# Both mixer halves of a layer in one block, four wide spatial matmuls, and layers written out

## The chip, the cores and the metric

One NeuronCore of a Trainium2 chip runs the whole program. The metric is the device time of one execution in microseconds (us). The engines are PE (TensorE: matmuls; PEld is its weight load), DVE (VectorE), ACT (ScalarE), POOL (GpSimd) and SP (SyncE, which here only issues DMAs).

## The reference, cut to what matters

The program is a decoder trunk of two layers on 1024 tokens of width 1024 in float32.

```python
for l in range(DEPTH):                                  # 2 layers
    h = rms_norm(x, attn_norm[l])
    proj = h @ w_in[l]                                  # columns split among three kinds of heads
    q, k, v, g_out, gk_low, u, vg, x_in, b_gate, c_gate = jnp.split(proj, split_points, axis=-1)
    o_gla = gla_mixer(q, k, v, g_out, gk_low, ...)      # gated linear attention, state carried over chunks of 64
    o_gmlp = gmlp_mixer(u, vg, ...)                     # u * (W_spatial @ normed(v) + b), chunks of 128, 4 heads of 64
    o_conv = conv_mixer(x_in, b_gate, c_gate, ...)      # causal convolution of 3 taps
    x = x + jnp.concatenate([o_gla, o_gmlp, o_conv], axis=-1) @ w_out[l]
    h = rms_norm(x, ffn_norm[l]).reshape(B * S, D)
    x = x + hier_moe(h, ...)                            # 32 experts, two for each token
return rms_norm(x, final_norm)
```

The spatial part of the gMLP heads is `mixed = einsum('hts,bnshd->bnthd', w, v32)`: for each of 4 heads one 128x128 matrix is applied to every chunk of 128 tokens, 64 columns each.

## The kernel before, in words

A layer is two calls of `mixer_half` (512 tokens each, four tiles of 128), then `moe` (routing, then blocks of 128 rows through the experts) and `combine`. The calls stand in two hardware loops at the end of `build`: `for L` over the layers (line 1585) and `for half` over the halves (line 1586), so each engine runs the same code again with L and half in registers. Each call ends in `phase` (line 98): the engines' programs stand in a `Block`, and behind it comes a barrier of all engines (lines 100 and 103), with which the semaphores are cleared.

Within a mixer half the order is written out by hand, one program for each engine, joined by semaphores:

- ACT and DVE scale the four X tiles by their row's factor into `xn` (lines 558 and 657, one tile on ACT and three on DVE). PE transposes `xn` with 32 matmuls against the identity, four into each of the eight PSUM banks (line 388). ACT writes each bank, scaled, to `hT_hi` (line 563), and DVE writes the remainder to `hT_lo` (line 661).
- The projection then runs in 72 weight chunks of 128 rows: groups gk_u, qk, v, g, vg, conv0, conv1 (56 chunks of `w_in`) and out0, out1 (16 chunks of `w_out`, on the mixed result `mT_hi`/`mT_lo`). Each product is three matmuls, high by high, high by low, low by high (line 534). A chunk of out0 or out1 is 12 matmuls with 512 columns. A chunk is loaded by SP (line 326, four raw buffers), rounded by ACT to `w_hi` (line 554, by the helper `high_to`), and POOL makes `w_lo` (line 353); five split buffers stand between these and PE.
- The projection's tiles rotate over banks 0 to 5 (`RING`). Banks 6 and 7 serve the small steps, which the table `between` puts ahead of certain chunks: transposes, the attention's matmuls, `spatial_mix` ahead of conv1's chunk 6, `um_transpose` ahead of the third chunk of out0. The lists `order6` and `order7` number the uses of these banks, and each use waits until the one ahead of it has been read.
- `V` and `GG` (values and gates of the attention) lie in the memory of `xn`.
- At the end DVE adds out0's and out1's tiles to X (line 798).
- `spatial_mix` (line 476) runs one matmul of 64 columns for each tile and head, 16 in all. For float32 operands the trace has two records for each matmul that is no transpose, so 16 are 32 records.

Of the kernel before, what the change touches and what calls it, by code (L numbers as in the profile page):

```python
# [12 lines left out]

# [13 lines left out]
P = 128  # L27
# [21 lines left out]
def build(nc, x, attn_norm, w_in, w_gk_up, b_gk, gla_norm, gmlp_norm, w_spatial, b_spatial, w_conv,  # L49
# [22 lines left out]
    with ExitStack() as whole:  # L72
        def sb(name, shape, dt=F32, ctx=whole):
            return ctx.enter_context(nc.sbuf_tensor(name, shape, dt))
# [19 lines left out]
        last_pair = sb("last_pair", [P, 1], I32)  # L94

# [39 lines left out]
        with ExitStack() as ctx:  # L135
            s_x = [ctx.enter_context(nc.semaphore(f"x_loaded{j}")) for j in range(NT)]
            s_pool = ctx.enter_context(nc.semaphore("pool_step"))
            s_sumsq, s_mean = (ctx.enter_context(nc.semaphore(n)) for n in ("sumsq0", "mean_square0"))
# [50 lines left out]
        def mixer_half(L, half):  # L189
            with ExitStack() as ctx:  # L190
                RAW, SPLIT = 4, 5
                ON_ACT = 1
# [40 lines left out]
                def sem(name):  # L233
                    sems.append(ctx.enter_context(nc.semaphore(name)))
# [5 lines left out]
                def rstd_of(i):  # L240
                    return row_rstd[:, bass.ds(half * HT_ + i, 1)]
# [34 lines left out]
                bank_of = lambda tile: banks[tile % RING]  # L276
# [4 lines left out]

                per_tile = [f"{n}{i}" for i in range(HT_) for n in ("sc", "kv", "o")]
                order6 = ["hT6", "glT", "gk1", "kd0"] + per_tile + ["ogT0", "ogT2", "mix0", "umT0"]
                order7 = ["hT7", "gk0", "kd1"] + per_tile + ["ogT1", "ogT3", "mix1", "umT1"]

                def tile_done(eng, name, j):

                    if j == tiles_of[name] - 1:
                        eng.wait_ge(chunk_used, KT * (group_no[name] + 1))
                    else:  # L290
                        eng.wait_ge(tile_ready, first_tile[name] - group_no[name] + j + 1)

                def tile_read(eng, name, j):

                    t = first_tile[name] + j
                    eng.wait_ge(bank_read[t % RING], t // RING + 2)

                def mixer_read(eng, b, use):

                    eng.wait_ge(bank_read[b], (order6 if b == 6 else order7).index(use) + 1)  # L300
# [14 lines left out]
                def mixer(block):  # L315
                    @block.sync
                    def _(sp):
                        sp.dma_start(gain_col[:], attn_norm[bass.ds(L, 1)].rearrange("a p k -> (a p) k")
                                     ).then_inc(param["gain"], 16)
                        for n, (name, kind, k, ncols) in enumerate(chunks):  # L320
# [23 lines left out]
                    def _(pool):  # L344
                        g = nc.gpsimd

                        def split(n):

                            ncols = chunks[n][3]
# [12 lines left out]
                        for n in range(SPLIT, len(chunks)):  # L362
                            if (chunks[n][0], chunks[n][2]) == ("conv0", 4):
                                pool.wait_ge(head_ms, 1)
                                g.tensor_tensor(hr[:], hs[:], minus_half[:, 0:HT_ * GLA_HEADS],
                                                ALU.pow).then_inc(head_rstd, 1)
                            if (chunks[n][0], chunks[n][2]) == ("conv0", 6):
                                pool.wait_ge(vg_ms, 1)
# [5 lines left out]
                    def _(pe):  # L374
                        mm, tr = nc.tensor.matmul, nc.tensor.transpose

                        def claim(b, name):

                            uses = (order6 if b == 6 else order7).index(name)
                            if uses:  # L380
                                pe.wait_ge(bank_read[b], uses)


                        pe.wait_ge(xn_act, ON_ACT)
                        pe.wait_ge(xn_dve, HT_ - ON_ACT)
                        for k in range(KT):
                            for i in range(HT_):
                                ins = tr(banks[k][:, i * P:(i + 1) * P], xn[:, i, k * P:(k + 1) * P], ident[:])
                            ins.then_inc(hT_tr, 1)

                        def gl_transpose():
                            claim(6, "glT")
                            pe.wait_ge(gl_ready, HT_)
# [4 lines left out]
                        def gate_logits():  # L398
                            pe.wait_ge(param["gk"], 32)
                            mixer_read(pe, 6, "glT")  # L400
                            for f in range(2):
                                claim(7 - f, f"gk{f}")
# [3 lines left out]
                        def kd_transpose():  # L406
                            pe.wait_ge(gated, 3)
                            for b in range(2):
                                claim(6 + b, f"kd{b}")
# [7 lines left out]
                        def score_tile(i):  # L417

                            toks = slice(i * P, (i + 1) * P)
                            claim(6, f"sc{i}")  # L420
                            claim(7, f"sc{i}")
# [6 lines left out]
                        def kv_tile(i):  # L428

                            claim(6, f"kv{i}")  # L430
                            claim(7, f"kv{i}")
                            mixer_read(pe, 6 + i // 2, f"kd{i // 2}")
                            tile_read(pe, "v", i)
# [9 lines left out]
                        def out_tile(i):  # L443

                            claim(6, f"o{i}")
                            claim(7, f"o{i}")
# [12 lines left out]
                        def og_transpose(h):  # L459
                            if h == 0:  # L460
                                pe.wait_ge(og_ready, HT_)
                            claim(6 + h % 2, f"ogT{h}")
# [4 lines left out]
                        def spatial_mix():  # L467
                            pe.wait_ge(sp_masked, 1)
                            pe.wait_ge(vg_normed, 1)
                            for i in range(HT_):  # L470
# [7 lines left out]
                                if i % 2:  # L478
                                    ins.then_inc(mixed, 1)

                        def um_transpose():
                            for b in range(2):
                                mixer_read(pe, 6 + b, f"mix{b}")
                            for f in range(2):
                                claim(6 + f, f"umT{f}")
# [7 lines left out]
                        for h in range(GLA_HEADS):  # L493
                            between[("conv1", h + 1)] = lambda h=h: og_transpose(h)
                        gla_slots = [("g", k) for k in range(KT)] + [("vg", k) for k in (1, 3, 5, 7)]
                        gla_steps = [(f, i) for i in range(HT_) for f in (score_tile, kv_tile, out_tile)]
                        for slot, (f, i) in zip(gla_slots, gla_steps):
                            between[slot] = lambda f=f, i=i: f(i)

                        n = 0  # L500
                        for name, kind, tiles, ncols in GROUPS:
                            src_hi, src_lo = (mT_hi, mT_lo) if name.startswith("out") else (hT_hi, hT_lo)
                            for kk in range(KT):
                                k = OUT_K[kk] if name.startswith("out") else kk
                                if (name, kk) in between:
                                    between[(name, kk)]()
                                pe.wait_ge(w_lo_ready, n + 1)
                                if name == "gk_u":
                                    pe.wait_ge(bank_read[kk], 1)
                                if name == "out0":  # L510
                                    if k < 4:
                                        mixer_read(pe, 6 + k % 2, f"ogT{k}")
                                    elif k < 6:
                                        mixer_read(pe, 2 + k, f"umT{k - 4}")
                                    else:
                                        pe.wait_ge(conv_split, k - 5)
                                hi, lo = w_hi[:, n % SPLIT, :], w_lo[:, n % SPLIT, :]
                                for j in range(tiles):
                                    tile = first_tile[name] + j
                                    if kk == 0:  # L520
                                        pe.wait_ge(bank_read[tile % RING], tile // RING + 1)
                                    dst = bank_of(tile)
# [18 lines left out]
                    def _(act):  # L541
                        link = chain(act, act_step)
                        a = nc.scalar.activation
                        at = lambda name, k: KT * group_no[name] + k
                        emitted = [0]

                        def high_to(name, k):

                            for n in range(emitted[0], at(name, k) + 1):
# [3 lines left out]
                                ncols = chunks[n][3]  # L553
# [3 lines left out]
                        for i in range(ON_ACT):  # L557
                            a(xn[:, i, :], x_tile(i), ACT.Copy, scale=rstd_of(i)).then_inc(xn_act, 1)
                        high_to("gk_u", RAW - 1)
                        act.wait_ge(param["gain"], 16)  # L560
                        for k in range(KT):
                            act.wait_ge(hT_tr, k + 1)
                            a(hT_hi[:, k, :], banks[k][:], ACT.Copy, scale=gain_col[:, k:k + 1]).then_inc(hT_hi_ready, 1)
                            if k == KT // 2:
                                high_to("gk_u", SPLIT - 1)

                        def tile_out(dst, name, j, func, cols=slice(0, BANK)):

                            t = first_tile[name] + j
                            a(dst, bank_of(t)[:, cols], func).then_inc(bank_read[t % RING], 1)  # L570

                        high_to("qk", 2)
                        for i in range(HT_):
                            tile_done(act, "gk_u", i)
# [1050 lines left out]
```

## Time and profile before

| what | value |
|---|---|
| median of 3 runs | 1724.1 us (1721.08 to 1729.14) |
| the profiled execution, its own time | 1718.4 us |
| its span | 1716.6 us |
| mean granted TensorE clock | 0.94 of full speed |
| PE busy | 1499.3 us (87%) |
| DVE busy | 1020.2 us (59%) |
| ACT busy | 881.9 us (51%) |
| POOL busy | 616.0 us (36%) |

All times in the trace are microseconds from the start of the span. A row of the timeline gives start, duration, engine, line, operation, what is written <- what is read, the shape, how many instructions were merged, and in brackets how long the engine had been idle and what released it; "q" behind an engine's name is its sequencer. The ends of matmuls are modelled, so on PE the distance from start to start counts, not the duration. In the order of time the span holds setup (0 to 18), the mixer halves of layer 0 (18 to 432), its experts and combine (to 855), the halves of layer 1 (859 to 1280), its experts and combine (to 1698), and the final norm.

### The profile page before, as it was taken

To read this page: it belongs to the slowest core of one execution; us is meant where nothing else is said; L and a number is where in the kernel's file an instruction comes from. 1 tells how busy PE (TensorE), PEld (TensorE's weight loads), DVE (VectorE), ACT (ScalarE), POOL (GpSimd) and SP (SyncE) were. 2 spreads that over 40 slices of the span, in tenths; PEclk is the share of its full clock that TensorE was granted. 3 is DMA by queue.
4 is the path that set the end of the run, shared out by engine and by line. 5 is a ranking of instruction groups with operands and counts; after the bars stand their busy time and mean duration, and the time that the engine had idled before them with its cause. 6 is when DMAs were issued, how large, how long until landed. Compare 5 with 4: busy or idle time off the path is not lost. (4 is left out here: it accounts for less than half of the span.)

```text
span 1716.6 us, 24433 instructions
## 1 busy us (share of the span) xinstructions
PE 1499.3 (87%) x7654; PEld 1208.0 (70%) x7654; DVE 1020.2 (59%) x1451; ACT 881.9 (51%) x1391; POOL 616.0 (36%) x472
## 2 busy tenths in 40 slices
PE   5999989999659999999199998999995899999960
PEld 4777878778348877777087887878872688777750
DVE  1225223261879999998532351223428899999956
ACT  6523244232348787777254332533322788777842
POOL 4526435263213422232044343544432234322310
PEclk9999999999869999999589999999997899999985
DMA  5313233131469999996543221432215899999937
GB/s 177 96 48 91 68 102 85 50 89 56 188 241 350 379 376 367 348 365 230 205 111 86 55 76 62 111 83 56 83 52 228 282 367 367 366 372 378 372 136 282
DMA packets 141848, 336.26 MB, mean 196 GB/s; under 512 B 29712, under 2 KB 63056, under 8 KB 133584
## 3 DMA queue, kind: packets, MB, share of 16 engines
q1 hardware_dynamic: 122768, 301.70, 50.8%
q0 software_dynamic: 19008, 33.60, 5.3%
q8 instruction: 46, 0.75, 0.2%
q14 instruction: 26, 0.21, 0.0%
HBM read 324.72 MB, written 46.14 MB: 216 GB/s over the span
## 5 line engine op out<-in xcount | busy, mean ns | idle before, releaser
L353 POOL TENSOR_TENSOR w_lo<-w_raw,w_hi 128x512 fp32r<-128x512 f32 (+3 forms) x288 | 346.7, 1220 | 441.4 <-ACT w_hi L554 441.0
L1405 DVE TENSOR_TENSOR gu_lo<-R_gu,gu_hi 128x1024 fp32r<-128x1024 f32 x256 | 298.8, 1217 | 25.0 <-ACT gu_hi L1343 24.7
L1343 ACT ACTIVATE gu_hi<-R_gu 128x1024 fp32r<-128x1024 f32 x256 | 253.7, 1054 | 89.6 <-DMA R_gu<-in_w_up_dram 54.2
L554 ACT ACTIVATE w_hi<-w_raw 128x512 fp32r<-128x512 f32 (+3 forms) x288 | 156.8, 561 | 232.2 <-PE bank L534 202.4
L1474 PE MATMUL bank<-gu_hi,xT_hi 128*128 128x512 f32 x512 | 208.8, 408 | 12.4 <-DVE xT_lo L1411 12.1
L1276 POOL DMA_INDIRECT XB<-h_rows,idx_in x68 | 108.5, 1595 | 287.1 <-PE bank L1464 260.4
L1476 PE MATMUL bank<-gu_hi,xT_lo 128*128 128x512 f32 x512 | 202.4, 395 | 0.0
L1475 PE MATMUL bank<-gu_lo,xT_hi 128*128 128x512 f32 x512 | 201.7, 394 | 0.0
L534 PE MATMUL bank<-w_hi,hT_hi 128*128 128x512 f32 (+2 forms) x512 | 179.2, 350 | 0.0
L534 PE MATMUL bank<-w_lo,hT_hi 128*128 128x512 f32 (+2 forms) x512 | 173.1, 338 | 0.0
L534 PE MATMUL bank<-w_hi,hT_lo 128*128 128x512 f32 (+2 forms) x512 | 173.0, 338 | 0.0
L1301 POOL DMA_INDIRECT y_rows<-YB,idx_out x64 | 96.2, 1504 | 193.5 <-DVE YB L1452 186.2
L1405 DVE TENSOR_TENSOR dn_lo<-R_dn,dn_hi 128x1024 fp32r<-128x1024 f32 x128 | 150.9, 1219 | 8.0 <-ACT dn_hi L1343 7.5
L534 PE MATMUL bank<-hT_hi,w_hi 128*128 128x512 f32 x320 | 129.6, 405 | 0.0
L1343 ACT ACTIVATE dn_hi<-R_dn 128x1024 fp32r<-128x1024 f32 x128 | 128.4, 1057 | 0.0
L1474 PEld LDWEIGHTS bank<-gu_hi,xT_hi 128*128 128x128 f32 x512 | 97.4, 190 | 41.5 <-issue 18.9
L534 PE MATMUL bank<-hT_hi,w_lo 128*128 128x512 f32 x320 | 126.4, 395 | 0.0
L534 PE MATMUL bank<-hT_lo,w_hi 128*128 128x512 f32 x320 | 126.2, 394 | 0.0
L1476 PEld LDWEIGHTS bank<-gu_hi,xT_lo 128*128 128x128 f32 x512 | 97.4, 190 | 21.4
L1503 PE MATMUL bank<-dn_hi,hbT_hi 128*128 128x512 f32 x256 | 106.4, 416 | 6.1 <-DVE dn_lo L1405 6.1
L1475 PEld LDWEIGHTS bank<-gu_lo,xT_hi 128*128 128x128 f32 x512 | 97.6, 191 | 18.8
L534 PEld LDWEIGHTS bank<-w_hi,hT_hi 128*128 128x128 f32 x512 | 96.6, 189 | 17.5 <-issue 5.5
(235 smaller groups left out, 2770.8 us busy)
## 6 DMA issues: line engine op xcount, KB each, us to landing
R_gu<-in_w_gate_dram SPq DMA_DIRECT2D x128, 512.0 KB, 6.2
R_gu<-in_w_up_dram SPq DMA_DIRECT2D x128, 512.0 KB, 14.9
R_dn<-in_w_down_dram SPq DMA_DIRECT2D x64, 1024.0 KB, 14.4
w_raw<-in_w_in_dram SPq DMA_DIRECT2D x96, 256.0 KB, 2.8
w_raw<-in_w_out_dram SPq DMA_DIRECT2D x64, 256.0 KB, 2.8
YT<-y_rows SPq DMA_DIRECT2D x32, 512.0 KB, 7.8
w_raw<-in_w_in_dram SPq DMA_DIRECT2D x64, 192.0 KB, 2.6
h_rows<-Hr SPq DMA_DIRECT2D x16, 512.0 KB, 3.0
```

The costliest lines, as they stand in the source:

```text
L353: g.tensor_tensor(w_lo[:, n % SPLIT, 0:ncols], raw, hi.bitcast(F32), ALU.subtract).then_inc(w_lo_ready, 1)
L534: ins = mm(dst, a, b, start=(kk == 0 and m == 0), stop=(kk == KT - 1 and m == 2))
L554: a(w_hi[:, n % SPLIT, 0:ncols], w_raw[:, n % RAW, 0:ncols], ACT.Copy).then_inc(w_hi_ready, 1)
L1276: g.indirect_dma_start(out=XB[s][:], out_offset=None, in_=h_dram[:, :], in_offset=bass.IndirectOffsetOnAxis(ap=idx_in[s][:, 0:1], axis=0), ...
L1301: g.indirect_dma_start(out=y_dram[:, :], out_offset=bass.IndirectOffsetOnAxis(ap=idx_out[s][:, 0:1], axis=0), in_=YB[s][:], in_offset=None ...
L1343: a(hi, raw, ACT.Copy).then_inc(unit_hi[u], 1)
L1405: v.tensor_tensor(lo, raw, hi.bitcast(F32), ALU.subtract).then_inc(unit_lo[u], 1)
L1474: mm(bk_gu[s][:], xT_hi[:, k, :], gu_hi[s][:, k, :], start=first, stop=False)
L1475: mm(bk_gu[s][:], xT_hi[:, k, :], gu_lo[s][:, k, :], start=False, stop=False)
L1476: ins = mm(bk_gu[s][:], xT_lo[:, k, :], gu_hi[s][:, k, :], start=False, stop=last)
L1503: mm(bk_y[o][:], hbT_hi[:, m, :], dn_hi[:, m, cols], start=first, stop=False)
```

## The change

1. `mixer_half(L, half)` becomes `mixer(L)`: one block and one barrier for both halves. The chunk list runs twice, without a break, on SP, ACT, POOL and PE; semaphore targets count on through half 1. The parameter loads and the masking of the spatial weights are done once a layer.
2. Half 1's `xn` is made by ACT alone (`ON_ACT = (1, HT_)`, four tiles), during half 0's out0. Its 32 transposes go in eight groups of four ahead of the last chunk of out0 and the first seven of out1, into banks 6 and 7 in turn. ACT's `hT_high` follows each group among the weight copies of out1. DVE does `hT_low` of group 0 ahead of the additions of out0, and the other seven between the additions of out0 and of out1.
3. `spatial_mix`: four matmuls of 256 columns (one for each head, over all four tiles) in place of 16 of 64. DVE's product with U becomes two operations of 256 for each bank instead of one of 512.
4. The loops over L and half are gone; layers are written out by Python, and the addresses of DMAs and tiles are constants. Semaphores come from an explicit list (`take_sem`).

```diff
-        def mixer_half(L, half):
+        def mixer(L):
...
-                ON_ACT = 1
+                ON_ACT = (1, HT_)
...
-                def x_tile(i):
-                    return X[:, bass.ds(half * HT_ + i, 1), :].rearrange("p a d -> p (a d)")
+                def x_tile(half, i):
+                    return X[:, half * HT_ + i, :]
...
+                        def next_h(half, k):
+                            if k == 0:
+                                pe.wait_ge(xn_act, sum(ON_ACT[:half + 1]))
+                                pe.wait_ge(xn_dve, (half + 1) * HT_ - sum(ON_ACT[:half + 1]))
+                            claim(half, 6 + k % 2, f"hT{k}")
+                            h_transpose(k, banks[6 + k % 2])
...
-                            for i in range(HT_):
-                                b = 6 + i // 2
-                                if i % 2 == 0:
-                                    claim(b, f"mix{i // 2}")
-                                for h in range(GM_HEADS):
-                                    at = (i % 2) * GM_W + h * GM_DH
-                                    ins = mm(banks[b][:, at:at + GM_DH], wspT[:, h, :],
-                                             VG[:, i, h * GM_DH:(h + 1) * GM_DH], start=True, stop=True)
+                            for h in range(GM_HEADS):
+                                b = 6 + h // 2
+                                if h % 2 == 0:
+                                    claim(half, b, f"mix{h // 2}")
+                                ins = mm(banks[b][:, (h % 2) * HT_ * GM_DH:(h % 2 + 1) * HT_ * GM_DH]
+                                         .rearrange("p (i c) -> p i c", i=HT_), wspT[:, h, :],
+                                         VG[:, :, h * GM_DH:(h + 1) * GM_DH], start=True, stop=True)
...
+                        for k in range(KT):
+                            between[("out0", 7) if k == 0 else ("out1", k - 1)] = (
+                                lambda half, k=k: next_h(half + 1, k) if half + 1 < HALVES else None)
...
+                            if half + 1 < HALVES:
+                                act.wait_ge(og_ready, (half + 1) * HT_)
+                                for i in range(ON_ACT[half + 1]):
+                                    if i == 2:
+                                        high_to(half, "out0", 7)
+                                    norm_tile(half + 1, i)
+                                act.wait_ge(chunk_used, half * NCHUNK + KT * group_no["out0"])
+                                for k in range(KT):
+                                    high_to(half, "out1", k)
+                                    hT_high(half + 1, k, banks[6 + k % 2])
+                                high_to(half + 1, "gk_u", 2)
+                            high_to(half, "out1", KT - 1)
...
+                            if half + 1 < HALVES:
+                                for i in range(ON_ACT[half + 1], HT_):
+                                    norm_tile(half + 1, i)
+                                hT_low(half + 1, 0, 6)
+                            add_out(0)
+                            if half + 1 < HALVES:
+                                for k in range(1, KT):
+                                    hT_low(half + 1, k, 6 + k % 2)
+                            add_out(1)
...
-        with nc.Fori(0, DEPTH) as L:
-            with nc.Fori(0, HALVES) as half:
-                mixer_half(L, half)
+        for L in range(DEPTH):
+            mixer(L)
             moe(L)
             combine()
```

How the instructions stand on PE at the end of half 0. Before, the last matmuls of out1, then the block's end and the loop's branch:

```order
L534 MATMUL bank<-w_hi,mT_hi 128x512
L534 MATMUL bank<-w_lo,mT_hi 128x512
L534 MATMUL bank<-w_hi,mT_lo 128x512
L100 UNCONDITIONAL_BRANCH
L1586 REGISTER_ALU
L1586 COMPARE_AND_BRANCH
```

The branch leads back to the top of the same code, where the next half begins with all of its transposes:

```order
L373 UNCONDITIONAL_BRANCH
L388 MATMUL bank<-ident,xn 128x128 x32
L534 MATMUL bank<-w_hi,hT_hi 128x272
L534 MATMUL bank<-w_lo,hT_hi 128x272
L534 MATMUL bank<-w_hi,hT_lo 128x272
```

Now, still on PE: the step from out0's chunk 6 to its chunk 7 (lines have moved; 574 is the old 534, 411 the old 388):

```order
L574 MATMUL bank<-w_hi,mT_hi 128x512
L574 MATMUL bank<-w_lo,mT_hi 128x512
L574 MATMUL bank<-w_hi,mT_lo 128x512
L411 MATMUL bank<-ident,xn 128x128 x4
L574 MATMUL bank<-w_hi,mT_hi 128x512
L574 MATMUL bank<-w_lo,mT_hi 128x512
L574 MATMUL bank<-w_hi,mT_lo 128x512
```

The 32 transposes have become eight such groups of four with a chunk of 12 matmuls between two groups, and no branch stands between half 0's last chunk and half 1's first.

ACT in half 0's output part. Before (bank numbers shown):

```order
L554 ACTIVATE w_hi<-w_raw 128x512 x3
L648 ACTIVATE mT_hi<-bank6 128x512
L648 ACTIVATE mT_hi<-bank7 128x512
L554 ACTIVATE w_hi<-w_raw 128x512 x10
L100 UNCONDITIONAL_BRANCH
```

Now (593 is the weight copy, 597 the norm, 601 the write of hT_hi):

```order
L593 ACTIVATE w_hi<-w_raw 128x512 x3
L694 ACTIVATE mT_hi<-bank6 128x512
L694 ACTIVATE mT_hi<-bank7 128x512
L597 ACTIVATE xn<-X,row_rstd 128x1024 x2
L593 ACTIVATE w_hi<-w_raw 128x512 x2
L597 ACTIVATE xn<-X,row_rstd 128x1024 x2
L593 ACTIVATE w_hi<-w_raw 128x512
L601 ACTIVATE hT_hi<-bank6,gain_col 128x512
L593 ACTIVATE w_hi<-w_raw 128x512
L601 ACTIVATE hT_hi<-bank7,gain_col 128x512
```

Four norm tiles and eight writes of `hT_hi` now stand among ten weight copies.

## Rows read from the trace of the kernel before

**Rows 1.** The four half passes by windows: span, us, busy (count), PEclk, DMA share, GB/s.
```profile
26.00:222.00 196.00, 194.47 (x1079) 159.15 (x1079) 64.39 (x94) 69.86 (x128) 90.42 (x71) 1.00 0.28 78
...
868.00:1067.00 199.00, 197.49 (x1080) 161.89 (x1079) 63.29 (x93) 69.14 (x126) 90.41 (x71) 0.98 0.28 77
1079.00:1279.00 200.00, 198.47 (x1085) 162.37 (x1083) 64.61 (x95) 69.48 (x127) 90.44 (x71) 0.98 0.27 76
```

**Rows 2.** Timeline, half boundary of layer 0: start, us, engine, line, op, count, [idle before, releaser].
```profile
220.73 2.73 DVE L798 TENSOR_TENSOR X<-X,bank 128x512 f32 x4 [19.14 <-PE bank L534]
...
222.00 0.39 PE L534 MATMUL bank<-w_lo,mT_hi 128*128 128x512 f32 x1
...
222.23 0.39 PE L534 MATMUL bank<-w_hi,mT_lo 128*128 128x512 f32 x1
...
226.21 1.15 ACT L558 ACTIVATE xn<-X,row_rstd 128x1024 f32 x1
...
228.48 5.58 PE L388 MATMUL bank<-ident,xn 128*128 128x128 f32 x32 [5.86 <-issue]
...
233.96 0.36 PE L534 MATMUL bank<-w_hi,hT_hi 128*128 128x272 f32 x1
```

**Rows 3.** The same boundary by windows, one stretch of it.
```profile
229.40:230.40 1.00, 1.00 (x6) 1.00 (x5) 0.00 (x0) 0.51 (x2) 0.92 (x3) 0.50 0.91 269
```

**Rows 4.** Timeline of PE, half boundary of layer 1.
```profile
1067.06 0.39 PE L534 MATMUL bank<-w_hi,mT_lo 128*128 128x512 f32 x1
...
1079.29 0.37 PE L534 MATMUL bank<-w_hi,hT_hi 128*128 128x272 f32 x1
```

**Rows 5.** Line 1586 (the loop over halves), layer 0's first branch on PE's sequencer.
```profile
L1586 PEldq COMPARE_BRANCH  x1: 3702/3702/3702, 224.6 to 224.6; - x1
```

**Rows 6.** Timeline of PE among half 0's conv1 chunks of layer 0.
```profile
156.47 0.60 PE L464 MATMUL bank<-ident,O 128*128 128x128 f32 x4
...
158.99 0.60 PE L464 MATMUL bank<-ident,O 128*128 128x128 f32 x4
```

**Rows 7.** Timeline of PE, the spatial matmuls of layer 0's half 0.
```profile
170.26 3.76 PE L476 MATMUL bank<-VG,wspT 128*128 128x64 f32 x32 [1.51 <-issue]
173.83 0.48 PE L534 MATMUL bank<-hT_hi,w_hi 128*128 128x512 f32 x1
```

**Rows 8.** Timeline of PE, gate logits: 512 columns, two records for each matmul.
```profile
47.02 1.98 PE L403 MATMUL bank<-SQ,gk_up 16*128 16x512 f32 x4
48.92 0.50 PE L534 MATMUL bank<-hT_hi,w_hi 128*128 128x512 f32 x1
```

**Rows 9.** Timeline of PE, spatial matmuls of layer 1's half 1.
```profile
1223.39 5.00 PE L476 MATMUL bank<-VG,wspT 128*128 128x64 f32 x32 [1.51 <-issue]
1228.14 0.77 PE L534 MATMUL bank<-hT_hi,w_hi 128*128 128x512 f32 x1
```

**Rows 10.** That stretch by windows.
```profile
1226.00:1228.00 2.00, 2.00 (x12) 2.00 (x11) 0.84 (x2) 0.00 (x0) 0.00 (x0) 0.50 0.69 215
```

**Rows 11.** Timeline, from layer 0's end to layer 1's first transposes.
```profile
852.82 1.67 POOL L127 TENSOR_TENSOR row_rstd<-row_ss,minus_half 128x8 f32<-128x8 f32 x1 [25.97 <-DVE row_ss L123]
...
859.10 1.28 ACT L558 ACT_TABLE_LOAD   x1 [6.57 <-issue]
859.21 2.08 DVE L657 TENSOR_SCALAR xn<-X,row_rstd 128x1024 f32 x3 [6.48 <-issue]
...
861.60 6.46 PE L388 MATMUL bank<-ident,xn 128*128 128x128 f32 x32 [41.87 <-ACT xn L558]
```

**Rows 12.** Timeline, from layer 0's half 1 into the expert phase.
```profile
429.42 2.72 DVE L798 TENSOR_TENSOR X<-X,bank 128x512 f32 x4 [19.15 <-PE bank L534]
...
433.25 1.92 POOL L963 MEMSET XB<- 128x1024 f32 x2 [13.45 <-POOLq L103]
```

**Rows 13.** The page, groups of instructions: the weight split on POOL and on ACT.
```profile
L353 POOL TENSOR_TENSOR w_lo<-w_raw,w_hi 128x512 fp32r<-128x512 f32 (+3 forms) x288 | 346.7, 1220 | 441.4 <-ACT w_hi L554 441.0
...
L554 ACT ACTIVATE w_hi<-w_raw 128x512 fp32r<-128x512 f32 (+3 forms) x288 | 156.8, 561 | 232.2 <-PE bank L534 202.4
```

More of the change, by code:

```diff
@@ L559, in _, with norm_tile, hT_high @@
-                        high_to("gk_u", RAW - 1)
+                        def norm_tile(half, i):
+                            a(xn[:, i, :], x_tile(half, i), ACT.Copy, scale=rstd_of(half, i)).then_inc(xn_act, 1)
+                        def hT_high(half, k, bank):
+                            act.wait_ge(hT_tr, half * KT + k + 1)
+                            a(hT_hi[:, k, :], bank[:], ACT.Copy, scale=gain_col[:, k:k + 1]).then_inc(hT_hi_ready, 1)
+                        for i in range(ON_ACT[0]):
+                            norm_tile(0, i)
@@ L560, in _ @@
+                        high_to(0, "gk_u", RAW - 1)
                         act.wait_ge(param["gain"], 16)
                         for k in range(KT):
-                            act.wait_ge(hT_tr, k + 1)
-                            a(hT_hi[:, k, :], banks[k][:], ACT.Copy, scale=gain_col[:, k:k + 1]).then_inc(hT_hi_ready, 1)
+                            hT_high(0, k, banks[k])
                             if k == KT // 2:
[L565 to L570, printed above, removed]
@@ L636, in _ @@
-                        high_to("conv1", 2)
-                        conv_out(0)
-                        act.wait_ge(param["gla"], 16)
-                        for h in range(GLA_HEADS):
-                            high_to("conv1", 3 + h)
-                            act.wait_ge(og_tr, h + 1)
-                            a(mT_hi[:, h, :], banks[6 + h % 2][:], ACT.Copy, scale=gla_gain[:]).then_inc(m_hi_ready, 1)
-                        high_to("out0", 2)
-                        conv_out(1)
-                        high_to("out0", 5)
@@ L646, in _, with tile_out @@
-                        for f in range(2):
-                            act.wait_ge(um_tr, f + 1)
-                            a(mT_hi[:, 4 + f, :], banks[6 + f][:], ACT.Copy).then_inc(m_hi_ready, 1)
-                        high_to("out1", KT - 1)
+                                high_to(0, "gk_u", SPLIT - 1)
+                        def tile_out(half, dst, name, j, func, cols=slice(0, BANK)):
+                            t = tile_no(half, name, j)
+                            a(dst, bank_of(half, name, j)[:, cols], func).then_inc(bank_read[t % RING], 1)
@@ L655, in _, with norm_tile, hT_low @@
                         flat = lambda t: t[:].rearrange("p a b -> p (a b)")
-                        for i in range(ON_ACT, HT_):
-                            v.tensor_scalar(xn[:, i, :], x_tile(i), rstd_of(i), None, ALU.mult).then_inc(xn_dve, 1)
+                        def norm_tile(half, i):
+                            v.tensor_scalar(xn[:, i, :], x_tile(half, i), rstd_of(half, i), None, ALU.mult
+                                            ).then_inc(xn_dve, 1)
+                        def hT_low(half, k, b):
+                            dve.wait_ge(hT_hi_ready, half * KT + k + 1)
+                            v.scalar_tensor_tensor(out=hT_lo[:, k, :], in0=banks[b][:], scalar=gain_col[:, k:k + 1],
+                                                   in1=hT_hi[:, k, :].bitcast(F32), op0=ALU.mult, op1=ALU.subtract
+                                                   ).then_inc(bank_read[b], 1)
@@ L658, in _ @@
+                        for i in range(ON_ACT[0], HT_):
+                            norm_tile(0, i)
                         dve.wait_ge(param["gain"], 16)
                         for k in range(KT):
[L660 to L663 removed]
```

584 lines of the change are left out of this document (310 added, 274 removed).

## The prediction

> **What bounds the kernel now.** I read the windows of the four half passes first. From its first to its last projection matmul a pass takes 196 to 200 us, and PE is busy in all but 1.5 of them [rows 1]; ACT and DVE stand at a third, POOL at under a half. So inside a pass PE is the bound, and only PE's own work, its clock or a gap between passes can be shortened. The expert phases are not touched, and their code keeps its inner loop, so I cost them at nothing.
>
> Next the timeline across the half boundary. In layer 0 the last matmul of half 0 starts at 222.23 and, at the distance of 0.23 from the one before it, is through at 222.46; half 1's first projection matmul starts at 233.96 [rows 2]. That is 11.50 us in which no projection runs: DVE adds out1 to X, all engines meet in the barrier, the norm is made by 227.36, PE starts its transposes at 228.48, and they take 5.5 us. PE is late by more than the norm: its branch back to the top of the loop took 3.7 us by itself [rows 5]. The transposes run at a granted clock of 0.50, the 1.2 GHz level, since PE had stood still before them [rows 3]. In layer 1 the boundary goes from 1067.29 to 1079.29, 12.00 us [rows 4].
>
> **The sum.** I go part by part, against the profiled execution (1718.4 us). That one lies 5.7 us under the median of 1724.1; I take the same difference off both.
>
> *A, the half boundary, twice.* The gap goes, and 32 transposes remain, in eight groups of four in PE's stream at full clock. The nearest rows are the attention's transposes: from one group of four to the next 2.52 us pass, with nine projection matmuls of 0.23 in between, so a group costs 2.52 - 9 x 0.23 = 0.45 us [rows 6], and eight cost 3.6. Layer 0 gains 11.50 - 3.6 = 7.9, layer 1 12.00 - 3.6 = 8.4: together 16.3 us.
>
> This holds if the moved work stays under cover. A slot of out0 or out1 is now 12 x 0.23 + 0.45 = 3.2 us. In it ACT does one weight copy of 0.56 on average [rows 13] and one hT_hi write, about the same; DVE one hT_lo of about 0.7 (like its additions, 2.73 for four [rows 2]); POOL one split of 1.22 [rows 13]. All fit more than once. The four norm tiles cost ACT 4 x 1.15 = 4.6 us [rows 2] and two weight copies stand among them, 5.7 in all; they begin after um_transpose, ahead of out0's third chunk, and are wanted five chunks later, 5 x 12 x 0.23 = 13.8 us. ACT's two mT_hi writes take a further 1.2. That leaves some 7 us. On DVE the four additions of out0 (2.7 us) stand ahead of hT_lo of group 1; only group 3, two slots later, wants that bank. out1's third tile wants out0's first to have been added: this addition now waits for group 0's hT_lo, some 1.5 us behind the transposes, and PE comes to that tile about 12 + 6 matmuls after them, 4 us. SP's queue runs on through the boundary with weights alone, and seven parameter loads and one masking drop out of half 1. In half 1's start the two last additions of out1 must free banks for gk_u's last two tiles; they are the first two tiles of out1, done before its last matmuls end. What could still show there is under 0.5 us. If the cover were gone, the bounds are 0 and the 7.9 to 8.4 us again, per layer.
>
> *B, the spatial matmuls, four times.* Now 32 records take 173.83 - 170.26 = 3.57 us, 0.11 each for 64 columns [rows 7]. With 512 columns four records take 48.92 - 47.02 = 1.90, 0.475 each [rows 8]. So 64 columns would stream in 0.06, and what they really pay is the weight load; 256 columns would stream in 0.24 and cover it. Four matmuls are eight records, 1.90 us. Gain 1.67 x 4 = 6.7 us. The bounds are 0 (if each record of a strided 256-column operand goes four times as slow as one of 64: 8 x 0.44 = 3.6) and 8 x 0.11 = 0.9 us, a gain of 2.7 each; I take the row of wide columns, as the new form is wide. The 1.5 us of idle ahead of them [rows 7] stay: PE waits there for DVE's last VG product, which is not touched. DVE's extra operation comes behind the matmuls and is wanted only ahead of out0's third chunk, so I cost it at nothing.
>
> *C, the loop over layers, once.* The last row factor of layer 0 is made at 854.49, but ACT and DVE start only at 859.10 and 859.21, with "issue" as the reason [rows 11]. Where the next phase follows without a loop's branch, it starts 433.25 - 432.14 = 1.11 us after the last work [rows 12]. So DVE would start at 855.6 and end its three tiles at 857.7. ACT's table load of 1.28, now at the head of the block, is gone there (Copy needs no other table), so DVE is last. PE would start at about 857.8 in place of 861.60: 3.8 us. The lower bound is 0, if the written-out layer's entry stalls too; the upper 4.6.
>
> The Trainium skill (Runtime: NRT & Kernel Launch, Instruction fetch mechanics) says that a taken branch out of the engine's small instruction buffer stops it until the target has been fetched. By that rule a block's entry, itself a branch, might stall as well, and C would give nothing, 26 in place of 30 in all. Against it the trace has the entry of the expert phase at 1.11 us [rows 12].
>
> *D, the clock behind the spatial step.* In layer 1's half 1 the same 16 matmuls took 1228.14 - 1223.39 = 4.75 us [rows 9], as the clock fell to 0.50 behind the wait and stayed low some microseconds [rows 10]. Half 0 of layer 1 has the same 0.98 mean; both passes are 3 to 4 us longer than layer 0's [rows 1]. So two of four such waits cost about 3 us each. The change removes the sparse 3.57 us behind the wait but not the wait. Between none and all four losing it (+6 to -6 us) I take one: the gain is 3.0 us.
>
> Sum: 16.3 + 6.7 + 3.8 + 3.0 = 29.8, say 30 us. 1718.4 - 30 = 1688.4 for an execution like the profiled one, and 1724.1 - 30 = **1694 us** for the median.
>
> **The rivals.**
> 1. *The clock goes another way.* The monitor's phase against the program shifts with every microsecond removed. None of the four waits loses the clock: 1691. All four lose it: 30 - 9 = 21 saved, 1703. For: two of four do so now, with the same 1.5 us of idle in each. The skill (TensorE: Matmul & The Clock Gate, The HAM clock gate) holds that the monitor runs free of the program, so that one kernel differs from run to run. By that rule the outcome is chance, and the time could be either of these two. Chance 0.25 for the two ends together.
> 2. *Only the boundary pays.* The wide spatial matmuls run no faster per column than the old ones (B is 0) or the layer's entry still stalls (C is 0): 1698 to 1701, both 1705. For: no row shows a 256-column operand in four pieces. Chance 0.15.
> 3. *ACT paces the output part.* A group of transposes, its hT_hi, its hT_lo and the next use of the bank form a ring over two banks, and PE stands in it. If a group's round of waits came to 3.2 us + 1 and every one of 16 slots lost 1 us, the sum falls to 14, 1710. Against: the round is 0.45 + 0.6 + 0.7 for two slots of 3.2. Chance 0.06.
> 4. *Slower than before.* The same ring, but with ACT's `hT_high` holding back the weight copies behind it on ACT: PE then finds no `w_lo` chunk, and the four-deep raw buffers run dry, so that each of the 16 chunks of out0 and out1 bears a full load, copy and split one after another. This decides once ACT runs more than two slots late; priced at 3 us a slot for eight slots in two layers it is 48 us lost against 30 saved: 1742. Against: behind each transposed group ACT has already copied the chunk after the next, and its load is under 1.2 of 3.2 us. Chance 0.03.
> 5. *The change doesn't do what it says:* transposes in the stream cost as much as at the boundary or the clock doesn't hold through it, since they carry few columns. At 0.5 clock a group would cost 0.7 [rows 2, 3], eight 5.6 us, and the matmuls between them double. One such drop of 8 us of low clock costs 4: 1698 to 1702. Chance 0.05.
>
> **How the numbers follow.** The forecast, with one loss of the clock, has 0.46, and 1 to 5 the rest. The range of 1683 to 1705 holds the forecast, rival 1 at both ends, most of rival 2 and rival 5, plus B's upper bound (1.0 x 4 = 4 more) and the spread of the runs shown, 1721 to 1729, of which the median may be off by 3. A measurement of this kernel tells about 0.5%, 8.6 us, from no change. Faster by more than that needs 1715 or less: all but rival 4 and a part of 3, 0.94. Within it 0.03, slower 0.03.
>
> **What would show it.** Right: from half 0's last output matmul to half 1's first under 0.7 us; eight groups of four transposes in out0 and out1 of half 0, 0.45 us each; granted clock 1.00 there; PE waits for `xn` or `hT_lo` nowhere in the stream; spatial matmuls in 1.9 us; layer 1's DVE norm 1.1 us after the last row factor. Wrong: idle PE ahead of out1's chunks, released by DVE hT_lo or by POOL w_lo; an idle stretch with "issue" at the layer's entry; more than two passes with a clock under 1.00; or an expert phase that changes its length by more than 2 us, for which I gave no term.

## The result, and the profile after

| | before | after |
|---|---|---|
| median | 1724.09 us (1721.08 to 1729.14, 4 runs) | 1673.98 us (1670.22 to 1676.74, 4 runs) |
| ratio | | 0.9705, 95% interval 0.9675 to 0.9735 |
| profiled execution | 1718.4 | 1674.63 |
| span | 1716.6 | 1672.9 |
| mean granted clock | 0.94 | 0.952 |

The change gains 50 us of the medians and 43.7 us of the two spans. I had forecast 30, with 1683 as the lower end; the result lies 9 us below it. The busy times on the page after:

```profile
PE 1475.1 (88%) x7558; PEld 1184.7 (71%) x7558; DVE 1017.8 (61%) x1451; ACT 879.4 (53%) x1391; POOL 608.8 (36%) x470
```

From barrier to barrier, read off SP's semaphore events behind it, the profiled executions divide as follows (us; "after" has one barrier for both halves; the loops' branches fall into the phase behind them):

| | setup | mixer, layer 0 | routing | experts | combine | mixer, layer 1 | routing | experts | combine | final |
|---|---|---|---|---|---|---|---|---|---|---|
| before | 17.9 | 206.4 + 208.7 | 50.8 | 342.6 | 28.8 | 214.0 + 211.5 | 49.9 | 339.1 | 28.7 | 18.2 |
| after | 17.2 | 403.0 | 49.5 | 339.5 | 28.3 | 402.5 | 49.5 | 336.9 | 28.7 | 17.7 |

35.1 us come from the mixers, 12.1 in layer 0 and 23.0 in layer 1; 5.3 from the expert phases, for which I had no term; 3.4 from the rest.

The half boundary, timeline of PE after, with the groups of four transposes in out0 and out1 and the passage into half 1 (rows 2 and 6 are its counterparts):

```profile
195.69 0.60 PE L411 MATMUL bank<-ident,xn 128*128 128x128 f32 x4
198.90 0.60 PE L411 MATMUL bank<-ident,xn 128*128 128x128 f32 x4
...
218.12 0.60 PE L411 MATMUL bank<-ident,xn 128*128 128x128 f32 x4
...
223.80 0.39 PE L574 MATMUL bank<-w_hi,mT_lo 128*128 128x512 f32 x1
224.03 0.28 PE L574 MATMUL bank<-w_hi,hT_hi 128*128 128x272 f32 x1
```

Eight groups stand 3.20 us apart (218.12 - 195.69 is 22.43, seven times 3.20), with nothing in brackets: no wait. That is 12 matmuls and 0.48 for a group, where I had 0.45. In layer 1 the eight groups stand 3.20 apart too, and the granted clock is 1.00 over both stretches. Half 1's first projection matmul follows half 0's last at 0.23 us, where 11.50 and 12.00 had passed [rows 2, 4].

The spatial step of half 0, layer 0, after [rows 7]. The row of DVE is the last product on VG:

```profile
167.50 2.19 DVE L841 TENSOR_TENSOR VG<-VG,gm_gain 128x1024 f32<-128x1024 f32 x1
169.79 1.97 PE L509 MATMUL bank<-VG,wspT 128*128 128x256 f32 x8 [1.51 <-issue]
171.41 0.59 PE L574 MATMUL bank<-hT_hi,w_hi 128*128 128x512 f32 x1
171.83 0.40 PE L574 MATMUL bank<-hT_lo,w_hi 128*128 128x512 f32 x1
```

The wait of 1.51 us is the same; it is marked "issue", but PE starts 0.10 us after DVE's product ends at 169.69. The matmuls take 1.62 to the start of the next one; as that one is held up by 0.19 behind them, the second next is the fairer mark: 2.04, where before it was 3.88. So the step is 1.84 us shorter. The clock around it, from the windows of 10 us over all four passes (PE, PEld, DVE, ACT, POOL busy; PEclk; DMA):

```profile
165.00:175.00 10.00, 8.49 (x38) 6.80 (x37) 7.73 (x10) 2.51 (x5) 6.68 (x4) 1.00 0.41 130
365.00:375.00 10.00, 8.48 (x38) 6.80 (x37) 6.70 (x10) 1.47 (x3) 5.33 (x3) 1.00 0.34 107
985.00:995.00 10.00, 8.49 (x38) 6.79 (x37) 7.48 (x10) 2.54 (x5) 6.68 (x4) 1.00 0.40 128
1185.00:1195.00 10.00, 8.48 (x38) 6.83 (x37) 6.68 (x11) 1.23 (x2) 5.07 (x3) 1.00 0.34 107
```

It is 1.00 behind all four, where both passes of layer 1 had fallen to 0.50 [rows 1, 10].

Layer 1's entry, timeline after [rows 11]:

```profile
835.16 1.67 POOL L143 TENSOR_TENSOR row_rstd<-row_ss,minus_half 128x8 f32<-128x8 f32 x1 [25.48 <-DVE row_ss L139]
...
837.62 1.15 ACT L597 ACTIVATE xn<-X,row_rstd 128x1024 f32<-128x1024 f32 x1 [2.75 <-PEq L119]
837.65 2.08 DVE L714 TENSOR_SCALAR xn<-X,row_rstd 128x1024 f32<-128x1024 f32 x3 [2.58 <-PEq L119]
```

DVE starts 0.82 us after the last row factor, not 4.72, and no table load stands ahead of ACT's tile.

### The profile page after: what moved, and what is told of

The parts are those of the page before. It is cut to its first block and busy times, and to the rows that moved or that the text cites. A ratio compares the mean times of both kernels' runs of the same rounds, so it can differ in the third digit from the quotient of the medians.

```text
span 1672.9 us, 23386 instructions
## 1 busy us (share of the span) xinstructions
PE 1475.1 (88%) x7558; PEld 1184.7 (71%) x7558; DVE 1017.8 (61%) x1451; ACT 879.4 (53%) x1391; POOL 608.8 (36%) x470
## 5 line engine op out<-in xcount | busy, mean ns | idle before, releaser
L1380 POOL DMA_INDIRECT y_rows<-YB,idx_out x64 | 90.1, 1408 | 191.9 <-DVE YB L1531 187.8
L773 DVE COPY_PREDICATED PT<-causal,bank 128x256 f32<-128x256 int32 x32 | 12.7, 447 | 161.4 <-PE bank L459 161.4
```

What stands on the lines that cost most here:

```text
L1380: g.indirect_dma_start(out=y_dram[:, :], out_offset=bass.IndirectOffsetOnAxis(ap=idx_out[s][:, 0:1], axis=0), in_=YB[s][:], in_offset=None ...
```

## The experiments

Two theories stood after the result. **Theory 1**: each part pays by itself, and the clock falls behind the spatial wait because sparse matmuls (few columns each, many weight loads) follow the wait. **Rivals**: the clock's fall is chance or comes from the wait alone, and the expert phases got shorter from the constant layer number. All but the last four, which are single profiled executions, were timed beside the kernel before, in two sets on two chips. In the first set (wide_only, narrow, unroll_only, layers_out) that kernel had 1722.03 us (17 runs), in the second (after_again, mix_later, narrow_later, bunched) 1725.27 (11 runs). Ratios are to these; times of kernels from different sets are compared only roughly.

### The spatial matmuls alone: wide_only

```diff
-                            for i in range(HT_):
-                                b = 6 + i // 2
...
+                            for h in range(GM_HEADS):
+                                b = 6 + h // 2
```

The kernel before, with the change's `spatial_mix` and DVE's part of it, and nothing else.

> The kernel before with the four wide spatial matmuls alone; loops and half boundaries stay. Theory 1 (the matmuls themselves pay 1.95 us in each of four halves, and the clock falls behind the spatial wait because the sparse 64-column matmuls follow it): 7.8 us from the matmuls, and clock 1.00 in all four passes, which gives back 6 more on an execution like the profiled one: ratio about 0.992. Rival (the wait of 1.5 us alone makes the clock fall): some passes still show a granted clock of 0.98, and the ratio is about 0.9955. Expert phases as before to 2 us under both.

Measured: 1703.8 us, ratio 0.9902 (0.9875 to 0.9929). No pass lost the clock behind the spatial step; the half boundaries still did, 6.8 us at 0.50 in each. The mixer phases are 205.1, 206.4, 209.5 and 206.9: 12.7 less than in the profile before, 7.4 for the matmuls and 5 to 6 for the two losses that are gone. The medians say 18 (12 to 22). With the average of three losses found below, 7.4 + 9 = 16 would be expected, which lies inside. The expert phases take 337.1 and 339.5.

### The change with the old spatial matmuls: narrow

```diff
-                            for h in range(GM_HEADS):
-                                b = 6 + h // 2
...
+                            for i in range(HT_):
+                                b = 6 + i // 2
```

> The changed kernel with the old 16 spatial matmuls of 64 columns. Theory 1: spatial matmuls 3.57 us again in each half where the clock holds, and one or more of the four passes loses the clock behind them; span 1681 to 1693 where the changed kernel had 1673, ratio 0.975 to 0.980. Rival (the clock was lost because of what the loops and barriers do around it): no loss in any pass, 1680 to 1681.

Measured: 1692.47 us, ratio 0.9839 (0.9816 to 0.9861), above the range of 0.975 to 0.980 that I expected. Two of four passes lost the clock. The stretch in layer 1's half 1, timeline and then window:

```profile
1195.78 6.00 PE L511 MATMUL bank<-VG,wspT 128*128 128x64 f32 x32 [1.51 <-issue]
```

```profile
1199.00:1201.00 2.00, 2.00 (x12) 2.00 (x11) 0.85 (x2) 0.00 (x0) 0.00 (x0) 0.50 0.46 132
```

So neither loops nor a barrier between the halves are needed for the fall. The time is further from the changed kernel's than I expected. The cleanest pair is the one profiled later on one chip: 1693.1 us with the narrow and 1675.3 with the wide matmuls. Of these 17.8 us, 13.3 lie in the mixers (819.0 to 805.7), which is 7.4 for the matmuls and 6 for two losses. The other 4.5 lie in phases that the edit doesn't touch, and no run here shows their cause.

### Loops written out, nothing else: unroll_only and layers_out

```diff
-        with nc.Fori(0, DEPTH) as L:
-            with nc.Fori(0, HALVES) as half:
-                mixer_half(L, half)
+        for L in range(DEPTH):
+            for half in range(HALVES):
+                mixer_half(L, half)
```

In `layers_out` only the outer loop is written out.

> The kernel before with both loops written out and constants for L and half; each half keeps its own block and barrier, all 32 transposes at its start, 64-column spatial matmuls. Theory 1: the entry of layer 1 comes 4 us earlier; at the half boundaries PE's branch of 3.7 us goes but the norm is still waited for, 1.5 us each: 7 us, ratio 0.996. If the 7 us that the routing and expert phases of the changed kernel are shorter come from the constant layer number, they are here too: 14 us, 0.992. Rival: those 7 us are the spread of executions, and the expert phases here are within 2 us of before on average.

> As unroll_only, but the loop over halves stays a hardware loop. Theory 1: the entry of layer 1 only, 4 us, ratio 0.9977; 3.7 us branches on PE stay at the half boundaries. With the expert phases shortened by the constant layer number: 11 us, 0.9936.

Measured: 1705.77 us, ratio 0.9911 (0.9888 to 0.9933), and 1715.44 us, 0.9968 (0.9954 to 0.9982). For `layers_out` that is near the 4 us expected; `unroll_only` gains 16 where I had expected 7. The outer loop is worth 5.5 to 6.6 us: 4 at the entry, 0.7 each in setup and final norm. The inner one is worth more than I expected. The boundary of layer 0 in `unroll_only`:

```profile
226.83 1.15 ACT L573 ACTIVATE xn<-X,row_rstd 128x1024 f32<-128x1024 f32 x1 [14.59 <-PEq L118]
...
229.08 5.35 PE L403 MATMUL bank<-ident,xn 128*128 128x128 f32 x32 [3.97 <-DVE xn L672]
```

PE idles 3.97 us, not 5.86, and is then released by the norm; ACT's table load is gone; the clock is low for 3.4 us in place of 6.8. Together that is 2.1 us a boundary, and some tenths at every phase behind a loop's end. These come to 7 of the 9.7 us between the two medians; the remaining 3 are inside the intervals, and one clock loss behind the spatial step less (3 of 4 passes against 4 of 4) would be as much. The short low stretch is not certain either: in the second profile of this kernel the clock was low for 6.8 us at layer 0's boundary and for 3.4 at layer 1's.

The expert phases are 339.6 and 339.8 here, 339.7 and 341.4 in `layers_out`: the constant layer number alone does not shorten them as the first two profiles seemed to show. More on this below.

### Where the wait goes: after_again, mix_later, narrow_later

`mix_later` is the changed kernel with one word changed, `narrow_later` the same on `narrow`, `after_again` the changed kernel as control.

```diff
-                                   ("conv1", 6): spatial_mix, ("out0", 2): um_transpose}
+                                   ("conv1", 7): spatial_mix, ("out0", 2): um_transpose}
```

> The changed kernel once more, as the control of this set and to see whether the clock holds behind the spatial step a second time. Theory 1 (sparse matmuls behind the wait make it fall, wide ones do not): granted clock 1.00 in all four passes, as in its first profile and in wide_only; ratio 0.970 to 0.973. Rival (chance): one or more of the four passes has a stretch at 0.50, span 3 us longer for each.

> The changed kernel with the spatial step one chunk later, ahead of conv1's chunk 7 in place of 6: nine projection matmuls (2.04 us) then stand where PE waited 1.5 us for DVE's VG product. If that wait is all that is on the path there, 4 x 1.5 = 6 us less than after_again (0.9965 of it), no other wait on PE. Rival: DVE's additions and products behind the step come later and PE waits at um_transpose or at out0 instead, no gain.

> As mix_later, with the old 16 matmuls of 64 columns: sparse matmuls with no wait ahead of them. If both are needed for the clock to fall, it is 1.00 in all four passes, and the time is 7.8 us over mix_later, so 14 to 16 us below narrow. If the sparse matmuls alone make it fall, some passes still lose 3 us each, and it is 6 us below narrow.

Measured: 1673.56 us (0.9712, 0.9686 to 0.9737), 1668.52 (0.9681, 0.9658 to 0.9705) and 1678.53 (0.9735, 0.971 to 0.976). In `mix_later` the wait has gone:

```profile
170.74 1.89 PE L509 MATMUL bank<-VG,wspT 128*128 128x256 f32 x8
172.28 0.58 PE L574 MATMUL bank<-hT_hi,w_hi 128*128 128x512 f32 x1
```

It is 5.0 us faster than the changed kernel beside it, near the 6 expected, and the fastest version here. In `narrow_later` the 32 narrow records follow without a wait too, and take 3.6 us at full clock:

```profile
368.53 3.68 PE L511 MATMUL bank<-VG,wspT 128*128 128x64 f32 x32
```

The clock held in all four passes of all three kernels. Over all profiles (the four below among them), passes with a stretch at 0.50 behind the spatial step:

| | 16 matmuls of 64 columns | 4 of 256 |
|---|---|---|
| wait of 1.5 us ahead | 20 of 28 (before 2 and 4, narrow 2 and 2, unroll_only 3 and 3, layers_out 4) | 0 of 20 (after, wide_only, after_again, bunched, after_look) |
| no wait | 0 of 4 (narrow_later) | 0 of 4 (mix_later) |

Both are needed, the wait and the sparse matmuls behind it. The lower left cell is the weakest, one profile, but the other executions of `narrow_later` agree with it: its five lie within 1677.8 to 1678.8 us at a mean granted clock of 0.950 to 0.951, where `narrow` has 0.944 to 0.948. What the runs don't separate is sparse from long: behind the wait the narrow matmuls also last 3.6 us where the wide ones last 1.6.

With the clock at 1.00 in both, narrow against wide is 10.0 us (1678.5 to 1668.5), where 7.8 was expected; 8.2 of it lie in the mixers (806.0 and 797.8). From `narrow` to `narrow_later` the mixers go from 818.1 and 819.0 in its two profiles to 806.0: 12 to 13 us, 6 for the waits and 6 for two losses of 3 us.

### The transposes not interleaved: bunched

```diff
-                        for k in range(KT):
-                            between[("out0", 7) if k == 0 else ("out1", k - 1)] = (
-                                lambda half, k=k: next_h(half + 1, k) if half + 1 < HALVES else None)
+                        between[("gk_u", 0)] = lambda half: [next_h(half, k) for k in range(KT)] if half else None
...
-                                for k in range(KT):
-                                    high_to(half, "out1", k)
-                                    hT_high(half + 1, k, banks[6 + k % 2])
                                 high_to(half + 1, "gk_u", 2)
+                                for k in range(KT):
+                                    hT_high(half + 1, k, banks[6 + k % 2])
```

DVE's `hT_low` calls stand behind both `add_out` accordingly.

> The changed kernel with half 1's eight groups of transposes all behind out1, in the same block, still on banks 6 and 7; the norm stays under out0. Theory 1 (it is the interleaving that pays, beside the barrier): the groups wait for ACT's 0.6 and DVE's 0.7 on their bank, two groups in about 2 us, 8 us in all where the stream had 3.84: 4 us more in each layer, 8 in all, if the clock holds; 3 more in each layer where it falls. Rival (barrier and branch were all of it): within 2 us of after_again.

Measured: 1686.51 us, ratio 0.9784 (0.9759 to 0.9809), 13 us over `after_again`; 8 to 14 had been expected. Timeline of PE:

```profile
220.83 1.03 PE L411 MATMUL bank<-ident,xn 128*128 128x128 f32 x8
222.99 1.31 PE L411 MATMUL bank<-ident,xn 128*128 128x128 f32 x8 [1.13 <-DVE hT_lo L716]
...
227.43 1.31 PE L411 MATMUL bank<-ident,xn 128*128 128x128 f32 x8 [0.91 <-DVE hT_lo L716]
228.50 0.37 PE L572 MATMUL bank<-w_hi,hT_hi 128*128 128x272 f32 x1
```

Two groups take 2.2 us, paced by DVE's release of the bank, and the boundary 7.67 us against 3.84 in the stream. Layer 0's mixer is 3.7 us longer and layer 1's 6.4, as the clock fell there for 3.4 us at the boundary; the rest of the 13 lies in other phases. So in layer 0, of the 7.7 us gained at the boundary about half is the barrier, the branch and the norm under cover, and the other half is the interleaving.

### One more profile of four kernels

Two questions were left: whether the profiled execution of the kernel before was a typical one, and whether the kernels with one block for both halves have shorter expert phases (12 phases so far, mean 337.6, against 339.9 for the 8 others). `before_look`, `unroll_look`, `narrow_look` and `after_look` are the kernels of those names unchanged, one profiled execution each, on one chip.

> One more profile of the kernel before, for two counts: passes that lose the clock behind the spatial step, and the length of the expert phases on the same chip as the next three. Sparse matmuls behind a wait: 2 to 4 of 4 passes lose it. Expert phases: 339 to 341 if the kernels with one block for both halves (mean of 12 phases 337.6) are really shorter there than the others (8 phases, 339.9); 336 to 339, like the next three, if that was the chip or the spread.

> One more profile of unroll_only (two blocks, constants). 2 to 4 of 4 passes lose the clock. Expert phases 339 to 341 if one block against two makes the difference, equal to narrow_look and after_look if not.

> One more profile of narrow (one block, 64-column spatial matmuls). 2 to 4 of 4 passes lose the clock. Expert phases 337 to 338 if one block is what shortens them.

> One more profile of the changed kernel. No pass loses the clock. Expert phases 336 to 338 if one block is what shortens them.

Measured: 1724.34, 1706.72, 1693.13 and 1675.33 us, with the clock lost in 4, 3, 2 and 0 passes. The kernel before took 1718.4 with two losses and 1724.3, about its median, with four. The mixer phases of `before_look` are 210.2, 211.7, 214.0 and 211.7; the two of layer 0, which had kept the clock in the first profile, are 3.8 and 3.0 longer, and the two of layer 1 are as before. So a loss costs 3.0 to 3.8 us. One of the two in `before_look`, windows again:

```profile
172.00:174.00 2.00, 2.00 (x13) 2.00 (x12) 1.32 (x2) 0.00 (x0) 0.74 (x1) 0.56 0.42 131
174.00:176.00 2.00, 2.00 (x11) 2.00 (x11) 0.07 (x2) 0.00 (x0) 0.00 (x0) 0.50 0.42 131
```

The expert phases are 340.2 and 339.4, 338.1 and 338.2, 340.5 and 338.8, 339.3 and 337.0. On one chip one block or two makes no difference (338.9 and 339.0). Over all profiles the layer in a register has a mean of 339.7 (6 phases) and a constant 338.4 (22), with single phases from 336.2 to 342.6. Split into one block (16 phases) and two (12), over all profiles, the means are 337.9 and 339.6. So what the change gives there is 1.3 to 1.6 us a phase, some 3 us for both phases, if it is anything; on one chip it doesn't show. It stays open; the rest of the 5.3 between the first two profiles is within the spread of single phases.

## Why the prediction was right or wrong

The direction was right, and so were the mechanisms of A, B and C; the size missed, and three steps failed: the number of clock losses in D, the phases costed at nothing, and the step from the profile to the median. Of the 20 us by which the median lies under the forecast, 3 are D, the clock, in the profiled pair; 8.7 are phases that I had costed at nothing; 6.3 are the difference between profiled execution and median, which I had carried over; and 2 are small misses in A, B and C.

*A, the half boundary: right, small miss.* Forecast 16.3. A group costs 0.48, so 11.50 and 12.00 less 3.84 give 15.8. In layer 0 there are 0.8 more; half 1's first chunks there waited three times for `hT_lo` before, 0.63 in all, and do so no more. The cover I named held: no slot shows a wait, and rivals 3 to 5 fall. With the transposes behind out1 instead, `bunched` shows 3.8 us more at the boundary.

*B, the spatial matmuls: right, 7.4 for the 6.7 forecast.* The eight records take a little less than the gate logits' rate had given.

*C, layer 1's entry: right, small miss.* 3.8 forecast. From the last row factor to PE's first transpose 7.11 us became 3.04, a gain of 4.1, and the transposes there take 0.6 less. Entering a block in written-out code did not stall: no branch in the traces of `unroll_only` or of the changed kernel takes over 1 us, where the kernel before has three on PE, 3.70, 3.86 and 3.36 us, all of them backward. By the rule of the Trainium skill (Runtime: NRT & Kernel Launch, Instruction fetch mechanics) the targets of these entries would have been fetched already; no run here shows the fetching itself.

*D, the clock: a step that failed.* I took the two losses of the profile as typical, and one as left. The runs show losses in 20 of 28 passes of kernels that have the wait and the narrow matmuls, and in none of 20 with the wide ones. The gain is not 3.0 but 3 us for each loss: 6 in the profiled pair, 12 against the profile with four, 9 on average. Whether a pass loses the clock at all hung on the wait and the narrow matmuls together, and the change removed one of the two; I had priced it as chance. Rival 1 named the outcome, no pass losing the clock, but put it down to the monitor's phase. By the Trainium skill (TensorE: Matmul & The Clock Gate, The HAM clock gate) the monitor runs free of the program, so that one kernel differs from run to run. The kernel before agrees with that, as it had 2 losses in one profile and 4 in the other; with the wide matmuls no variation was left, 0 of 4 in five profiles.

*Costed at nothing: the second step that failed.* Setup, routing, combine and final norm gave 0.7, 1.7, 0.5 and 0.5 us; `unroll_only` has most of it, so it comes with the written-out code, which I had counted only at the entry of layer 1. The expert phases got 3.1 and 2.2 us shorter, over the 2 us that I had named as a sign of being wrong. Over all profiles some 3 of these 5.3 can be due to the change, and their cause is not shown.

*The step from the profile to the median: the third that failed.* I carried the 5.7 us between the profiled execution before and its median over unchanged; after the change the profiled execution lies 0.6 us above its median, and in `after_again` 2.1 below. The execution before was a mild one, with two losses where the average is 2.9, which is 2.6 us; one with four took 1724.3. In 28 further runs of the kernel before the time is longer where the mean granted clock is lower: three at 0.942 took 1713.6 to 1716.3, nine at 0.937 and 0.938 took 1721.8 to 1727.6. That fits, but in which stages these runs lost the clock is not on record. So 2.6 of the 6.3 us are step D once more, and the rest is open.

Put together for the profiled pair: 15.8 + 0.8 (A), 7.4 (B), 4.7 (C), 6.0 (D) and 3.4 (small phases) are 38.1, and 5.3 in the expert phases make 43.4 of the 43.7. For the medians the same terms, with 8.6 for the average number of losses and 3 for the expert phases, give 44 of 50; some 6 us are not accounted for.

## What to carry to other kernels

Before a wait of PE is costed by its length, look at the granted clock of the stretch behind it, in every pass of the profile: what follows a short wait decides whether it costs 1.5 us or 4.5. Where a clock loss appears in some passes only, it may appear in others in the next execution, so price it by how often it occurs over the runs, not by the one profile, and don't carry the difference between a profiled execution and the median over to a kernel that removes its cause. Work at a boundary that PE must do anyway is cheapest between its other matmuls, provided that each slot holds the other engines' part with room.

## What the runs showed of the hardware

- A wait of 1.5 us followed by 32 records of 64 columns (3.6 us at full clock) put PE to the 1.2 GHz level for 6.8 us in 20 of 28 passes; the same wait followed by 8 records of 256 columns in none of 20, and the narrow matmuls without the wait in none of 4. Whether it is their sparseness or their length is not separated.
- PE's backward branch over a mixer half took 3.7 us in layer 0 and 3.4 in layer 1, while ACT and DVE reached their next instruction in 0.25 and 0.36 us after the same branch. Behind the branch over a whole layer PE needed 3.9, ACT, DVE and SP 3.4 to 3.5, and POOL 0.25.
- The head of the loop over halves carried a table load of 1.28 us on ACT, at each of its four entries; with the loop written out it is gone.
